# Row tiles of a Mamba and attention trunk: eight hi-weight products, then eight lo-weight products, instead of in turn

### What does this kernel compute?

```python
for layer in range(2):
    mix = mamba2_mixer(h, w_in, ..., w_out) if layer == 0 else attention(h, w_q, sinks, w_o, k, v)
    h = layernorm(ALPHA * h + mix, ln_g[layer, 0], ln_b[layer, 0])
    h = layernorm(ALPHA * h + square(relu(h @ w1[layer])) @ w2[layer], ln_g[layer, 1], ln_b[layer, 1])
```

### Which lines change?

In each chunk the eight hi products come first, in the order of before, then the eight lo products. Operands, sizes and sums are the same, and the ring slot is given back after the chunk's last product, as before.

```diff
-                        w = slice(k * P, (k + 1) * P)
-                        e.matmul(ps[:, b, :].rearrange("p (a n) -> p a n", a=2), whi[:, s, w], act[:, kt, :, :],
-                                 start=(kt == 0), stop=False)
-                        last = e.matmul(ps[:, b, T:2 * T], wlo[:, s, w], act[:, kt, 0, :],
-                                        start=False, stop=(kt == KT - 1))
+                        e.matmul(ps[:, b, :].rearrange("p (a n) -> p a n", a=2), whi[:, s, k * P:(k + 1) * P],
+                                 act[:, kt, :, :], start=(kt == 0), stop=False)
+                        if k == 7:
+                            for j in range(8):
+                                last = e.matmul(ps[:, b, T:2 * T], wlo[:, s, j * P:(j + 1) * P],
+                                                act[:, 8 * h + j, 0, :], start=False, stop=(8 * h + j == KT - 1))
                     last.then_inc(w_used, C.up(w_used))
```

### What does the profiler show before the change?

How to read it: one execution, slowest core, us unless ns; L and a number is a source line. 1 busy time by engine, 2 the same in 40 slices (tenths; PEclk the granted TensorE clock), 3 DMA queues, 4 the chain that set the end, 5 groups by cost and what they waited for, 6 DMA issues and landing times.

```text
span 2465.3 us, 33685 instructions
## 1 busy us (share of the span) xinstructions
PE 2424.5 (98%) x12336; PEld 2051.9 (83%) x12336; DVE 1616.7 (66%) x2163; ACT 1141.4 (46%) x1583; POOL 68.8 (3%) x83
## 2 busy tenths in 40 slices
PE   7999999999999999999999999999999999999998
PEld 6888888888888888888888888888888888888886
DVE  6888888886568556556556576655875655654655
ACT  4545544554345445445444454453643443443542
POOL 0100100000000000000000000000000000000000
PEclk9999999999999999999999999999999999999999
DMA  7555656545557666566566545225665655655653
GB/s 217 166 167 163 170 162 170 170 137 211 207 171 223 223 193 188 192 188 189 196 189 187 195 151 201 103 95 196 179 222 192 187 192 190 187 188 188 194 190 111
DMA packets 486485, 446.17 MB, mean 181 GB/s; under 512 B 13616, under 2 KB 359904, under 8 KB 485072
## 3 DMA queue, kind: packets, MB, share of 16 engines
q1 hardware_dynamic: 484608, 433.52, 56.3%
q0 software_dynamic: 1744, 10.81, 1.2%
HBM read 442.18 MB, written 2.10 MB: 180 GB/s over the span
## 4 chain that ended last, share of the span: by engine, by line
PE 92%; DVE 4%; ACT 2%; DMA 1%; issue 1%; POOL 0%; DVEq 0%; SPq 0%; ACTq 0%
PE ps L442 25%; PE ps L460 15%; PE ps L462 15%; PE ps L461 15%; PE ps L444 13%; DVE wlo L1265 2%; PE ps L513 2%; PE ps L595 1%; ACT whi L837 1%; PE ps L494 1%; PE ps L492 1%; PE ps L493 1%; PE ps L750 1%; PE ps L730 1%; DMA raw<-in_mlp_w 0%
## 5 line engine op out<-in xcount | busy, mean ns | idle before, releaser
L1265 DVE TENSOR_TENSOR wlo<-raw,whi 128x1024 fp32r<-128x1024 f32 x818 | 998.1, 1225 | 564.2 <-ACT whi L837 556.1
L837 ACT ACTIVATE whi<-raw 128x1024 fp32r<-128x1024 f32 x818 | 861.3, 1057 | 765.3 <-PE ps L462 521.9
L442 PE MATMUL ps<-actA,whi 128*128 128x512 f32 x2704 | 963.0, 400 | 6.2 <-DVE wlo L1265 4.9
L444 PE MATMUL ps<-actA,wlo 128*128 128x256 f32 x2704 | 760.0, 281 | 0.0
L442 PEld LDWEIGHTS ps<-actA,whi 128*128 128x128 f32 x2704 | 509.6, 188 | 132.2 <-issue 7.2
L444 PEld LDWEIGHTS ps<-actA,wlo 128*128 128x128 f32 x2704 | 512.5, 190 | 2.7 <-issue 1.7
L460 PE MATMUL ps<-whi,actB 128*128 128x512 f32 x1056 | 412.6, 391 | 0.0
L462 PE MATMUL ps<-whi,actB 128*128 128x512 f32 x1056 | 411.0, 389 | 0.0
L461 PE MATMUL ps<-wlo,actB 128*128 128x512 f32 x1056 | 410.9, 389 | 0.0
L462 PEld LDWEIGHTS ps<-whi,actB 128*128 128x128 f32 x1056 | 198.2, 188 | 41.6
L460 PEld LDWEIGHTS ps<-whi,actB 128*128 128x128 f32 x1056 | 198.2, 188 | 40.9
(11 more groups left out here) (222 smaller groups left out, 1808.7 us busy)
## 6 DMA issues: line engine op xcount, KB each, us to landing
raw<-in_mlp_w SPq DMA_DIRECT2D x512, 512.0 KB, 3.9
raw<-in_a_w_in SPq DMA_DIRECT2D x162, 512.0 KB, 4.0
raw<-in_a_w_out SPq DMA_DIRECT2D x64, 512.0 KB, 4.0
raw<-in_b_w_q SPq DMA_DIRECT2D x32, 512.0 KB, 4.5
raw<-in_b_w_o SPq DMA_DIRECT2D x32, 512.0 KB, 3.6
raw<-in_kv_w SPq DMA_DIRECT2D x16, 512.0 KB, 3.5
gb<-in_ln_g POOLq DMA_DIRECT2D x4, 1024.0 KB, 7.5
gb<-in_ln_b POOLq DMA_DIRECT2D x4, 1024.0 KB, 10.0
```

Source lines behind the costliest of these rows:

```text
L442: e.matmul(ps[:, b, :].rearrange("p (a n) -> p a n", a=2), whi[:, s, w], act[:, kt, :, :], start=(kt == 0), stop=False)
L444: last = e.matmul(ps[:, b, T:2 * T], wlo[:, s, w], act[:, kt, 0, :], start=False, stop=(kt == KT - 1))
L837: e.activation(whi[:, s, :], raw[:, r, :], ACT.Copy).then_inc(w_hi_done, C.up(w_hi_done))
L1265: e.tensor_tensor(wlo[:, s, :], raw[:, r, :], whi[:, s, :].bitcast(F32), ALU.subtract).then_inc(w_split, C.up(w_split))
```

### What were the times without the change?

| | |
|---|---|
| median of 3 executions | 2467.03 us (2464.87 to 2467.62) |
| the profiled execution | 2467.14 us |
| span of its profile | 2465.3 us |
| PE (TensorE) busy | 2424.5 us, 98% of the span, 12336 products |
| PEld (weight loads) busy | 2051.9 us, 83% |
| DVE (VectorE) busy | 1616.7 us, 66% |
| ACT (ScalarE) busy | 1141.4 us, 46% |
| HBM | 180 GB/s over the span |
| granted TensorE clock, mean | 0.997 |

### What happened to the run time?

Change in run time: -0.31%.

| | before | after |
|---|---|---|
| median of 19 executions | 2467.03 us (2462.25 to 2472.11) | 2459.46 us (2457.50 to 2463.58) |
| ratio to before, 95% interval | | 0.9969 (0.9962 to 0.9976) |
| the profiled execution | 2467.14 us | 2461.03 us |
| span of its profile | 2465.3 us | 2459.2 us |
| PE busy | 2424.5 us | 2418.3 us |

The kernel became 0.31% faster, 7.6 us, where 18 us were forecast. On the page after, the chain's shares by engine are those of the earlier trace rows but for a point of DMA, and the hi products' mean duration fell from 400 to 395 ns. The last line is the lo products' (L441 and L445 are the hi and the lo product now).

What follows compares the result with a forecast made beforehand. TensorE, with 92% of the span, was taken to bound the kernel. 2704 x 7/8 x 9 ns gave 21 us, cut to 18 us off for the Mamba groups: 2449 us, range 2432 to 2468.

Steps and rivals of the forecast that it cites:

- What bounds the kernel: Where the change acts, TensorE bounds with 92% of the span, VectorE 4%; the pace of 2704 hi and lo pairs counts.
- a load already fits into a lo's time: Row tiles: the next hi's load starts with the lo, the hi 0.11 us later; so a lo keeps 117 ns.
- The hi at 227 ns: Row tiles: seven of eight hi, now ahead of another hi, fall from 236 to 227 ns, some 9 ns each.
- the prediction's other doubt: If the 9 ns come from the row tiles' own operands, not alternation, nothing changes; within 0.2% had chance 0.24.
- The Mamba groups give some back: Mamba groups: VectorE's split of the weights ends part of the chain, so 18 us off is counted instead of 21.
- The rival: Back-to-back lo each pay the whole 0.19 us load: 62 ns a pair, 168 us in all, 2635 us; slower 0.12.

### Why was the prediction wrong?

The direction was right and the measured 2459.46 us lies in the range of 2432 to 2468, but the gain was 7.6 us where 18 us were forecast. The step that failed is the one on the weight load: "a load already fits into a lo's time", so that the seven hi behind a hi would come down to 227 ns and a lo would stay at 117. (A hi is a product with a tile of the hi weights, with 512 moving columns; a lo is one with a tile of the lo weights, with 256. Times of products are from start to start.) Measured after the change, a hi takes 230 ns and a lo 119 on average in the MLP stages.

**What bounds the kernel.** This part held. TensorE makes up 92% of the chain before and after, and the row-tile stages of the profiled executions gained 7.3 us together. The profiled spans differ by 6.1 us: 1.6 us were lost in a column stage in which the granted clock was 0.53 for 3.6 us after the change and 1.00 before. Profiles of other kernels have that fall and lack it in either order, so the order alone doesn't set it.

**The main cause: the short product doesn't cover the weight load for nothing, in either order.** With a narrower load behind it a lo takes 113 ns, and a hi whose load costs nothing 227 ns, 340 ns for a pair. This was measured in the old order with hi weight tiles of half the width: the loads that fall into the lo's time were shorter, a pair took 340 ns instead of 353, and the kernel 2439.65 us, 27 us less than before. In the new order, with seven of eight lo weight tiles of half the width, the third to seventh lo of each eight fell from 120 to 113 ns, and the kernel took 2448.41 us, 11 us less than with the change alone. The full load of 128 weight columns has a pace of its own: with the lo's moving columns halved in the new order, a lo behind a lo still took 112 ns, and the kernel (one execution) fell by 12 us only. A load that comes every 112 ns beside a product of 113 leaves hardly any slack. These runs show that the excess goes with the width of the load; how the two together come to 120 ns stays open. The Trainium skill has both halves of this on its page "TensorE: Matmul & The Clock Gate": its section "LDWEIGHTS (loading the stationary operand)" puts a load at columns / 1.2 ns, by which 128 columns are an estimated 107 ns, near the 112 measured here; its section "Back-to-back issue gap" says that the spacing of products is set by the load and the product together, as these runs show.

**What the order can change.** All 2704 lo products have a wide load behind them before and after; the new order only lets its price fall otherwise. Above 340 ns a pair, alternation paid 13 ns in most stages, and eight and eight pay 9. The prediction took back 9 ns for each of seven hi in eight and charged the lo nothing, 7.9 ns a pair. Measured in the MLP stages it was 4.2: a hi gave back 6 ns, to 230, and a lo paid 2 more, 119. So about half of what is missing lies with the lo and half with the hi.

**The hi at 227 ns.** In a run of eight hi behind eight lo, only the sixth to eighth took 227 ns; the first five took 228 to 236. That isn't due to the row tile's operands, the prediction's other doubt: with a lo product widened to 512 columns, all took 227 ns, in runs and in turn. Nor does it follow the number of switches: with runs of two the kernel took 2459.61 us, the same as with runs of eight. Nor is it the load of the whole lo run: with seven of eight lo weight tiles of half the width the first five hi still took 228 to 236 ns. With long products ahead it is gone; why five hi pay behind short ones stays open.

**The Mamba groups give some back.** Right in direction, but not by the reason given, that VectorE's split of the weights ends part of the chain there. After the first group TensorE waits for VectorE in none of these row tiles, before or after. Their pairs were cheaper to begin with: 351 ns where no wait or other product stands between them, against 353 in the MLPs, for a reason that stays open. They gained 2.4 ns a pair instead of the 4.2 of the MLP stages, 0.23 us a group. That is about 1.2 us less over seven groups; 3 us were allowed for.

**The rival.** It said that back-to-back lo products would each pay the recorded load of 188 ns, and that the kernel would take 2635 us. The mechanism was the right one, at a fraction of the size: recorded loads overlap, so that one starts every 112 ns in a run of lo products of 128 columns, and not every 188, and a lo behind a lo came out at 120 ns. The prediction put it aside because the next hi starts 0.11 us after the lo. That start shows that a load gets done in this time; it doesn't show that it costs nothing, as the 353 ns of the pair against 340 already contained the price.

**Not foreseen.** One MLP stage of the profiled execution before ran at 346.5 ns a pair, hi 230 and lo 117, and lost 0.6 us by the change. Why it did, in the same order and at the same clock, stays open; it shows that the price of alternation isn't a fixed one, and that the 4.2 ns a pair are the difference of two paces that the order alone doesn't set.

### What carries over to other kernels?

Where each product loads its own weights, compare the time of the shortest product with the pace of a load, measured from start to start (here 112 ns for 128 columns), before reordering: where the two were nearly equal, as here, grouping the short products made them dearer and gave back part of what the long ones gained. The order was worth 0.3%. Narrower loads behind the short products took away more of the price, though in these runs by leaving out part of the work. To see what a product costs by itself, narrow the load next to it and measure its start-to-start distance.

### What did the runs show of the hardware that was not expected?

- The recorded length of a weight load (188 to 192 ns for 128 columns) isn't its pace: behind products of 128 columns loads followed one another at 112 ns.
- Products of one length and one weight width kept 227 ns for 512 float32r columns whichever buffers they alternated between. The page "TensorE: Matmul & The Clock Gate" of the Trainium skill, section "Back-to-back issue gap", gives columns / 2.4 + 2.5 ns for the isolated gap at the full clock, by which 512 columns are an estimated 216 ns and 256 are 109; here it was 227 and 113, at a granted clock of 1.00 (2.4 GHz) in these stages, so the measured distances stand.
- A short product can push its load onto the next one: the hi behind eight lo of 128 columns took 283 ns, where it takes 233 behind eight lo of 256, while the first of those lo took 59.
